# Second block's attention: each head group's keys padded with zeros to 128 rows

## The edit

The keys of the selected and the window branch move from `kv` to a new buffer `kz`, which has one copy for each group with the other group's 64 partitions at zero. GpSimd clears those halves in two memsets at the start of each mixer, ScalarE writes each of the two key units as two half-height activations, and each score product reads all 128 partitions of the queries and of `kz`. The zeros cancel the other group's head, which shares the 128 partitions. `kv` keeps raw keys and values only.

```diff
-    nqT, kv = M.get(1024, (4, 256)), M.get(1024, (4, 256))
+    nqT, kv, kz = M.get(1024, (4, 256)), M.get(512, (2, 256)), M.get(1024, (2, 2, 256))
...
             pe.wait_ge(att_in[l], 48)
+            pe.wait_ge(*zeroed[l, "kz"])
             mm(bank(b), [(ident_r, al[a][:, h0:h0 + nh, :])], True, False, True)
             o = bank(b).rearrange("p (h s) -> p h s", h=nh)
             for i in range(nh):
-                pr, m = head(h0 + i)
-                ins = mm(o[:, i, :], [(nqT[pr, m, quarter(a)], kv[pr, 1 + br, 0:w_])], False, i == nh - 1, True)
+                hh = h0 + i
+                ins = mm(o[:, i, :], [(nqT[:, hh % 4, quarter(a)], kz[:, hh // 4, br, 0:w_])], False, i == nh - 1, True)
...
+                elif c in (12, 15):
+                    f(kv[:, c // 15, :], src, AF.Identity, bias=bias).then_inc(*X.act.up(("col", l, j)))
                 else:
-                    f(kv[:, c - 12, :], src, AF.Identity, bias=bias).then_inc(*X.act.up(("col", l, j)))
+                    for g in range(2):
+                        r = slice(64 * g, 64 * g + 64)
+                        f(kz[r, g, c - 13, :], src[r], AF.Identity,
+                          bias=bias[r]).then_inc(*X.act.up(("col", l, j) if g else None))
...
             pool.memset(hvm, 0.0).then_inc(*zeroed.up((l, "hv")))
+            for g in range(2):
+                pool.wait_ge(*zeroed.now)
+                pool.memset(kz[64 - 64 * g:128 - 64 * g, g], 0.0).then_inc(*zeroed.up((l, "kz") if g else None))
             load(wab, dr["lru_w"][l].rearrange("m p n -> p m n"), lru_in[l])
...
-            for i, (src, pos) in enumerate(((0, "posk"), (3, "posv"))):
+            for i, (src, pos) in enumerate(((0, "posk"), (1, "posv"))):
```

## The computation

```python
for l in range(DEPTH):
    h = x @ w_in[l] + b_in[l]
    lru_x, lru_gate, q, kc_raw, vc_raw, ks_, vs_, kw_, vw_, gts = jnp.split(h, offsets, axis=-1)
    y_lru = _rg_lru(lru_x, lru_gate, ...)
    kc, vc = _compress(kv(kc_raw), ...), _compress(kv(vc_raw), ...)
    y_nsa = _nsa(q, kc, vc, kv(ks_), kv(vs_), kv(kw_), kv(vw_), gts)
    ...
# in _nsa, for each block of 128 queries (G = 2 groups, R = 4 heads of a group, hd = 64)
s = jnp.einsum('bqgrd,bgqnld->bgrqnl', q_blk, k_sel) - slopes * jnp.abs(dist_s)
p_s = softmax(where(dist_s >= 0, s, NEG)); o_s = p_s @ v_sel
s = jnp.einsum('bqgrd,bkgd->bgrqk', q_blk, k_w) - slopes * dist_w
p_w = softmax(where(valid_w, s, NEG));     o_w = p_w @ v_w
return g0 * o_c + g1 * o_s + g2 * o_w
```

## Baseline

| | |
|---|---|
| time, median of 3 | 2864.41 us |
| profiled execution | 2861.78 us, span 2860.0 us |
| TensorE matmul busy | 2762.7 us (97%) |
| VectorE, ScalarE, GpSimd busy | 2208.3, 1601.4, 87.0 us |
| chain that ended last | TensorE 83%, VectorE 11%, ScalarE 4% |
| mean granted TensorE clock | 0.99 |

### Its profile

The page is one execution under the profiler, slowest core; times in us unless marked ns, Lnnn a source line. Parts: engine busy times, 40 slices in busy tenths (PEclk is TensorE's granted clock), DMA queues, the critical chain, the costliest instruction groups (busy, mean ns, idle before and its releaser), DMA issues.

```text
span 2860.0 us, 45138 instructions
## 1 busy us (share of the span) xinstructions
PE 2762.7 (97%) x16972; PEld 2428.3 (85%) x16972; DVE 2208.3 (77%) x3851; ACT 1601.4 (56%) x2771; POOL 87.0 (3%) x150
## 2 busy tenths in 40 slices
PE   8898999999999999999999999999999999999998
PEld 5676887977888879999998888888899999988886
DVE  4666888886665668999887878865789988778877
ACT  3433554344554644678894554545457789754553
POOL 1000111010002000000000000020000000000000
PEclk9999999999999999999999999999999999999999
DMA  8433777764556235666668777752466665687775
GB/s 294 144 115 128 263 256 250 242 243 155 185 190 231 89 120 182 207 211 202 196 194 266 242 241 242 234 195 68 148 195 213 209 198 193 213 263 242 242 241 164
DMA packets 211289, 579.69 MB, mean 203 GB/s; under 512 B 24097, under 2 KB 87873, under 8 KB 210049
## 3 DMA queue, kind: packets, MB, share of 16 engines
q1 hardware_dynamic: 161568, 491.00, 52.9%
q0 software_dynamic: 13792, 53.28, 5.5%
q10 hardware_dynamic: 35712, 32.52, 3.3%
HBM read 541.05 MB, written 35.65 MB: 202 GB/s over the span
## 4 chain that ended last, share of the span: by engine, by line
PE 83%; DVE 11%; ACT 4%; issue 1%; DMA 0%; ACTq 0%; DVEq 0%; POOLq 0%
PE psum L758 83%; DVE gmem L2155 3%; DVE wr L2155 2%; DVE gmem L2158 2%; ACT gmem L1544 2%; DVE xmem L2158 1%; ACT crf L1544 1%; DVE xr L2155 1%; ACT wr L1544 0%; DVE xmem L2155 0%; DVE small L2934 0%; PE psum L839 0%; DVE gmem L3048 0%; ACT xmem L1544 0%; DMA raw<-in_ada_w 0%
## 5 line engine op out<-in xcount | busy, mean ns | idle before, releaser
L2155 DVE TENSOR_TENSOR wr<-raw,wr 128x1024 fp32r<-128x1024 f32 (+1 forms) x814 | 995.6, 1224 | 415.5 <-ACT wr L1544 411.1
L758 PE MATMUL psum<-xr,wr 128*128 128x256 f32 (+1 forms) x9760 | 1291.7, 292 | 13.9 <-DVE xr L2155 9.3
L758 PEld LDWEIGHTS psum<-xr,wr 128*128 128x128 f32 x9760 | 1236.2, 192 | 57.9 <-DVE xr L2155 14.7
L1544 ACT ACTIVATE wr<-raw 128x1024 fp32r<-128x1024 f32 x808 | 848.0, 1050 | 279.8 <-PE psum L758 258.4
L758 PE MATMUL psum<-wr,cr 128*128 128x512 f32 x3072 | 697.4, 389 | 5.0 <-DVE cr L2155 5.0
L758 PEld LDWEIGHTS psum<-wr,cr 128*128 128x128 f32 x3072 | 576.4, 188 | 125.7 <-ACT cr L1544 3.3
L1544 ACT ACTIVATE cr<-xmem 128x256 fp32r<-128x256 f32 x256 | 107.2, 419 | 337.9 <-PE psum L758 335.8
L1544 ACT ACTIVATE gmem<-psum 128x512 f32<-128x512 f32 (+2 forms) x303 | 169.2, 570 | 215.4 <-PE psum L758 190.1
L758 PE MATMUL psum<-wr,xr 128*128 128x512 f32 (+1 forms) x960 | 237.8, 401 | 8.2 <-DVE gmem L2155 3.7
L758 PEld LDWEIGHTS psum<-wr,xr 128*128 128x128 f32 x960 | 177.1, 194 | 52.5 <-issue 6.5
L2158 DVE SCALAR_TENSOR_TENSOR oh_r<-cst,keep,keep_r 128x256 fp32r<-128x256 f32 x512 | 213.3, 479 | 0.0
(11 more groups left out here) (173 smaller groups left out, 1522.1 us busy)
## 6 DMA issues: line engine op xcount, KB each, us to landing
raw<-in_uv SPq DMA_DIRECT2D x512, 512.0 KB, 4.9
raw<-in_ffn_in SPq DMA_DIRECT2D x88, 512.0 KB, 3.7
gs<-xmem ACTq DMA_DIRECT2D x248, 128.0 KB, 3.7
xmem<-gs SPq DMA_DIRECT2D x248, 128.0 KB, 4.4
gmem<-in_ada_w POOLq DMA_DIRECT2D x56, 512.0 KB, 4.8
raw<-in_ffn_out SPq DMA_DIRECT2D x44, 512.0 KB, 4.2
raw<-in_ada_w SPq DMA_DIRECT2D x40, 512.0 KB, 4.1
raw<-in_ret_a SPq DMA_DIRECT2D x32, 512.0 KB, 4.3
```

Source lines behind the costliest of these rows:

```text
L758: ins = pe.matmul(o, a, b, start=first and i == 0, stop=final and i == len(pairs) - 1, skip_group_check=skip)
L1544: return act.activation(o, a, func, **k)
L2155: return dve.tensor_tensor(o, a, b, op)
```

## On the chip

Change in run time: -0.34%.

The kernel after takes 2854.15 us (median of 14 runs, 2849.46 to 2862.97) against 2863.86 us before (median of 14 runs, 2858.92 to 2867.12). The ratio is 0.9966, 95% interval [0.9958, 0.9974]: 9.7 us less.

A forecast was written before the change was run, and what follows sets the result against it. TensorE was taken to bound the kernel where the change acts. Clock gains of 3.5 us and three times 3.0 us made 12.5 us; with something left for a fall that stays, it forecast 2853 us, range 2847 to 2863 us.

The forecast's parts named there:

- four falls of TensorE's clock: Two falls in each mixer: 3.5 us for the first and 3.0 us for each other, 12.5 us to gain.
- the full-height products would keep the clock up: At the score groups and weight products behind them, full clock would return: 12.5 us, less something for a fall that stays.
- the products themselves give nothing: On TensorE, no product is taken away and 64 or 128 rows stream as many columns: no gain by instruction count.
- comes on top: Extra gain, given no size, if changes between 64 and 128 rows cost TensorE a little in each of 24 groups.
- waits for the exponentials would take something back: At the first mixer's first fall, waits would cut 5.1 us of full-speed work to a counted 3.5 us.
- the first fall: First mixer's first steps: three 4 us windows lose 0.41, 0.50 and 0.37 of full speed; 3.5 us counted as gain.
- the added work is off the chain: Two more half-height activations per key unit and two GpSimd memsets per mixer: small, off the chain that ended last.
- The case for a slower kernel: Few-column products cause the falls; memsets delay the compressed branch about 1.5 us a mixer: 2867 us. Slower by over 0.2%: 0.06.

## Looking back

### Why the time was right and half of its reason was not

The forecast was 2853 us, 11.4 us less than the 2864.4 us known then. It came from four falls of TensorE's clock, 12.5 us in all, of which most would go, and nothing else was in the sum. The kernel takes 2854.15 us against 2863.86 us, 9.7 us less. The main cause is that the attention's score products no longer read another number of rows than their neighbours: all 128, in place of 64. With all of the change kept and only the score products put back to 64 rows, the kernel took 2863.04 us, the time of the kernel before (ratio 0.9996 [0.9985, 1.0007]). The gain has two parts: 5.8 us at equal clock, from weight loads that now run under the product before them, and 3.9 us from a clock that falls less. The split comes from a fit over 79 runs and is good to about 1 us. (Reading the two traces where both run at full clock gives 4.9 us for the first part, and a later wait takes back some 0.8 us of that.)

**That the full-height products would keep the clock up: right in kind, too large in size.** In the kernel before, the granted clock fell from 1.00 to 0.50 of full speed in or right behind 64-row score groups, four times in the trace. One group of each fall is longer than the same group at full clock: 1.76 us against 1.13 us at the first, and 1.73, 1.89 and 2.07 us against 1.16 us at the others. Windows of before, one for each fall (columns: PE, PEld, DVE, ACT, POOL busy, granted clock, DMA share, GB/s):

```profile
962.00:966.00 4.00, 4.00 (x11) 2.29 (x10) 3.12 (x5) 2.83 (x9) 0.00 (x0) 0.50 0.01 4
1006.00:1009.00 3.00, 3.00 (x8) 2.32 (x8) 0.38 (x1) 1.51 (x8) 0.00 (x0) 0.50 0.54 175
1976.00:1979.00 3.00, 3.00 (x9) 2.32 (x8) 1.98 (x3) 0.98 (x6) 0.00 (x0) 0.50 0.22 41
1985.00:1988.00 3.00, 3.00 (x8) 2.32 (x8) 1.43 (x3) 1.51 (x8) 0.00 (x0) 0.50 0.38 106
```

That products over more rows would hold the clock up was the author's assumption. The 12.5 us rest on it, and no run shows it by itself. What the runs showed in its place: the time lost to the low clock, averaged over runs, went from 32.3 us to 25.7 us, 6.6 us and not 12.5 us, and by the fit over all runs only 0.59 of it shows in the time. This is the term that was mis-sized: nearly all of four falls was taken as gone and as time won, from one trace of before, with nothing for falls that come up elsewhere. Inside the attention steps (the 12 score groups of each mixer and the products laid between them) the falls did mostly go, from 15.4 us lost in the trace before to 3.4 us in the trace after. In the second mixer both are gone (twelve weight products take 2.98 us where they took 5.24 us); the first mixer has two shorter ones, behind a wait of 2.15 us that was 1.18 us before and behind products of one column (twelve weight products at 4.07 us). But behind the steps, where the kernel before lost nothing, the kernel after lost 6.8 us in three falls (granted clock 0.67 from 1018 to 1021 us, 0.50 from 1040 to 1042 us, 0.50 from 1994 to 1997 us). Two of them begin in the last value products, whose wait for VectorE had grown (1.17 to 1.54 us in the second mixer).

Two kernels speak for the rows, and against the stalls between products, as what the clock followed inside the steps. With only the four-head groups at full height, the clock fell at no four-head group, where it had fallen three times before, but still at two-head groups (granted clock 0.50 from 958 to 964 us). With a small 64-row product put ahead of each group, the stalls were back (0.91 us from transposes to bias product, against 0.64 us with the same product over 128 rows), and the mean clock was as high as with the same product over 128 rows (0.993).

The fall at the first steps of the first mixer had no idle gap ahead of it. In the kernel before, TensorE was busy for the whole of the 3 us just ahead (columns: PE, PEld, DVE, ACT, POOL busy, granted clock, DMA share, GB/s):

```profile
955.00:958.00 3.00, 3.00 (x21) 2.36 (x20) 1.59 (x7) 0.39 (x1) 0.00 (x0) 1.00 0.70 213
```

It was also busy for 4.00 of 4.00 us in each of the next two windows, at granted clocks of 0.59 and 0.50. Idle time did not decide elsewhere either: in the kernel after, the wait of 2.15 us in the first mixer was followed by a fall (granted clock 0.79 and 0.78 in the two windows from 986 to 994 us), and the same wait in the second mixer was not (1.00 from 1960 to 1980 us).

**That the products themselves give nothing: wrong.** There are as many products as before, 16972, over as many columns. One instruction of 256 columns is as long over 128 rows as over 64 (medians 378 and 376 ns at full clock), and the groups are shorter all the same. In the kernel before, the weight load of the first 64-row product started only 0.41 us after the start of the full-height product ahead of it, where after the change it starts 0.08 us after. The load of the next full-height product waited likewise, with 0.33 us of idle. From bias product to bias product, one group took 1.47 us before and 0.99 us after. The forecast named changes between 64 and 128 rows as something that "comes on top" and left it without a size, though the trace of before shows these waits. A kernel with one product of 15 columns ahead of each group prices it by itself: over 64 rows it took 2854.53 us and over 128 rows 2851.8 us. At equal clock the mean spans are 3.5 us apart (standard error 0.7 us).

A full-height load started 0.08 us into a full-height product of 0.48 us. It was the load for another height that waited, 0.41 us from the product's start, though its rows are among those of the running product.

**That waits for the exponentials would take something back: right, but not where it was counted.** The forecast took 1.6 us off the gain of the first fall for it. In the second mixer, at full clock, it came off the groups' gain: TensorE's wait for the first exponentials grew from 1.15 to 2.14 us and a later one for VectorE from 1.18 to 2.15 us, so that nine groups of a mixer brought 1.15 us and the other three 1.3 us.

**That the added work is off the chain: right.** With the two memsets and two more activations a mixer alone, the kernel took 2863.04 us against 2864.46 us before; at equal clock the two are 0.1 us apart (standard error 0.6 us). The forecast counted two more activations for each key unit. There is one more for each, four in the whole trace (2775 against 2771).

**The case for a slower kernel came in part.** It had the falls stay or come at other places, and the memsets delay the compressed branch, for 2867 us. Falls did come at other places: five in the two mixers where there had been four, most of them shorter, with 10.2 us lost in place of 15.4 us. The memsets take 1.10 us of GpSimd at the first mixer and delayed nothing that shows in the time.

So the total was close by luck, because two errors met. The clock's gain was summed up to 12.5 us where 3.9 us came, and 5.8 us of faster groups were not in the sum.

### What to carry to other kernels

Short 64-row products between full-height ones cost twice in this kernel. Each change of height exposed a weight load, some 0.2 us a change (0.48 us for the two changes of a group), and in or right behind such products the granted clock fell to 0.50. Padding the short contraction with zeros took no additional product. It removed the stalls and most of the falls inside the steps, and other falls came up behind them. Price such a group from bias product to bias product in the trace, and look at when its weight load starts against the product ahead of it; then follow what it hands to the next wait. A gain by the clock should not be read from one trace, nor from the stage of the change alone: the spans of the kernel after lie 13.5 us apart between its own runs, at mean clocks from 0.987 to 0.993.

### What the runs showed of the hardware that was not expected

- One float32 product of 15 columns over 128 rows, put ahead of each of the 24 groups, came with a better clock: 20.0 us lost to low clock (standard error 2.2 us, 7 runs) against 25.7 us without it (1.5 us, 14 runs). The kernel was not slower (2851.8 us, ratio [0.9947, 0.9975], against 2854.15 us, ratio [0.9958, 0.9974]). The same product over 64 rows lost 20.3 us. Why is open, and the difference is about two standard errors.
- The spans of the kernel after vary somewhat more than those of the kernel before: standard deviation 4.1 us in 14 runs (2847.6 us at a clock of 0.993 to 2861.1 us at 0.987) against 2.9 us in 28.
- What stays open is which part of the clock's gain is due to the rows and which to the steps having moved in time. The positions of the falls speak for the rows, but the share was not measured by itself. Why falls came up behind the steps is open too; longer waits for VectorE stand ahead of two of the three (1.51 us in the first mixer, 1.54 us in the second).
